# Loading, summing and norming the cross-attention memory in two dead stick-breaking rows

### What does this kernel compute?

```python
D_MODEL, SEQ, N_MEM, XATTN_HEADS = 1024, 1024, 256, 4

h = rms_norm(x, norm_mix[l])
p = h @ w_in[l]                      # 1024 -> 3904 columns, four mixer groups
y_a = rwkv7_mixer(...)               # two halves of channels (0 and 1) in the kernel
y_b = conformer_conv_mixer(...)
y_c = hgrn2_mixer(...)
y_d = stick_breaking_mixer(...)
y = jnp.concatenate([y_a, y_b, y_c, y_d], axis=-1)
x = x + y @ w_out[l]
hx = rms_norm(x, norm_xattn[l])
mn = rms_norm(mem, norm_mem[l])      # the part that the change moves
x = x + memory_cross_attention(hx, mn, wq[l], wk[l], wv[l], wo[l])   # k = mn @ wk, v = mn @ wv
return rms_norm(x, norm_final)
```

### Which lines change?

The memory is loaded in two halves into rows 0 and 2 of `B` (`S_K`, `S_V`), which stick-breaking attention uses until its second half's output (`sbo 1`). Each half is squared into `raw`, which the token shift uses, and summed into `xm`; `m` stages up to the norm no longer wait for the last split projection. `mhi 0`, the copy into `mem_hi`, waits for it. A memory projection's first four pieces wait for the first half of `mem_lo` only, and the weights of the first three memory tiles wait for the projection that used their slot before. The order of tiles, of stages and of loads is new. The rows of `TILE_ORDER`, `MERGE` and `LOADS` that the diff replaces are a new deal of the same tiles, with two stages of kind `m` more.

```diff
--- before.py
+++ after.py
@@ -64,24 +64,25 @@
 EXP_SET = "natural_log_exp_and_others"
 SIG_SET = "sigmoid_and_others"
 TILE_ORDER = (
-    ('s', 0, 'q'), ('rw', 0, 'r'), ('rw', 0, 'v'), ('rw', 1, 'r'), ('rw', 1, 'gate'), ('s', 0, 'v'), ('rw', 1, 'v'), ('cv', 0, 'glu'), ('cv', 0, 'gate'),
-    ('cv', 1, 'glu'), ('s', 0, 'gate'), ('rw', 0, 'gate'), ('cv', 1, 'gate'), ('s', 1, 'gate'), ('s', 1, 'v'), ('s', 1, 'k'), ('s', 1, 'q'),
+    ('s', 0, 'q'), ('rw', 0, 'r'), ('rw', 0, 'v'), ('rw', 1, 'r'), ('rw', 1, 'gate'), ('s', 0, 'v'), ('rw', 1, 'v'), ('cv', 0, 'glu'), ('cv', 1, 'glu'),
+    ('cv', 0, 'gate'), ('s', 0, 'gate'), ('rw', 0, 'gate'), ('s', 1, 'gate'), ('cv', 1, 'gate'), ('s', 1, 'v'), ('s', 1, 'k'), ('s', 1, 'q'),
     ('cv', 1, 'val'), ('cv', 0, 'val'), ('h', 0, 'gate'), ('h', 1, 'q'), ('h', 0, 'q'), ('h', 0, 'f'), ('h', 0, 'i'), ('h', 1, 'gate'), ('h', 1, 'f'),
     ('h', 1, 'i'), ('mk', 0), ('mk', 4), ('mk', 3), ('mk', 1), ('mk', 7), ('mk', 2), ('mk', 5), ('mv', 0), ('mk', 6), ('mv', 1), ('mv', 2), ('mv', 3),
 )
 TILE_KINDS = FIRST_TILES + TILE_ORDER
 
 MERGE = (
...
-
-LOADS = "S L4 S L2 S L5 S2 L S L S2 L5 S L3 M2 O4 L8 X L5 E"
...
+
+LOADS = "S L3 S L4 S L5 S2 L2 S L6 S3 M L M O4 L8 X L5 E"
 
 
 def sb_units():
@@ -227,12 +228,14 @@
         step(stick, ("sbo", i), proj("s", i, "gate"))
 
     mem = []
-    step(mem, ("msq",), *[proj(*t) for t in TILE_ORDER if not unsplit(t)])
-    step(mem, ("msum",))
+    whole = [t for t in FIRST_TILES + TILE_ORDER if not unsplit(t)]
+    for q in range(2):
+        step(mem, ("msq", q), ("sbo", 1))
+        step(mem, ("msum", q))
     step(mem, ("mrs",))
     for q in range(2):
         step(mem, ("mnorm", q))
-    step(mem, ("mhi", 0))
+    step(mem, ("mhi", 0), *[proj(*t) for t in whole[len(FIRST_TILES):]])
     for q in range(2):
         step(mem, ("mlo", q))
         if q == 0:
@@ -241,7 +244,7 @@
     users = [(t, p) for t in TILE_ORDER if of_memory(t) for p in weight_parts(t)]
     split = []
     for n, (t, p) in enumerate(users):
-        slot = [proj(*users[n - SPLIT_SLOTS][0])] if n >= SPLIT_SLOTS else [("msq",)]
+        slot = [proj(*users[n - SPLIT_SLOTS][0])] if n >= SPLIT_SLOTS else [proj(*whole[n - SPLIT_SLOTS])]
         step(split, ("mws",) + t + (p,), *slot, *raw_needs(t, p))
 
     tail = []
@@ -275,13 +278,13 @@
     return [("proj",) + XW + (0,)] + [("proj",) + t + (h,) for t in FIRST_TILES for h in range(2)]
 
 
-def piece_needs(kind):
+def piece_needs(kind, k):
 
     if kind[:2] == ("s", 1) and kind[2] in "kv":
         return [("sbo", 0)]
     if kind[0] == "h" and kind[2] in "fi":
         return [("sbo", 1) if kind[1] else ("rfin", 0)]
-    return [("mlo", 1)] + [("mws",) + kind + (p,) for p in weight_parts(kind)] if of_memory(kind) else (
+    return [("mlo", int(k >= KT // 2))] + [("mws",) + kind + (p,) for p in weight_parts(kind)] if of_memory(kind) else (
         raw_needs(kind) if unsplit(kind) else [])
 
 
@@ -300,7 +303,7 @@
                 put(*chains[turn[0]].pop(0))
                 continue
             kind, h, k = pieces.pop(0)
-            put(("piece",) + kind + (h, k), piece_needs(kind))
+            put(("piece",) + kind + (h, k), piece_needs(kind, k))
             if k == max(k for _, k in piece_list(kind)):
                 put(("proj",) + kind + (min(h, 1),))
     assert not pieces and not any(chains.values())
@@ -707,8 +710,9 @@
         def bonus(p):
             return A[:, rr[p], 2 * P:3 * P]
 
-        mem_raw, mem_sq = vals[:, :, :].rearrange("p m (k n) -> p (m k) n", n=M), keysT[:, :, :]
-        mem_sum, mem_rs = (wraw[:, 0, 2 * i:2 * i + 2, :].rearrange("p k n -> p (k n)") for i in range(2))
+        mem_raw = [B[:, i, :].rearrange("p (k n) -> p k n", n=M) for i in (S_K, S_V)]
+        mem_sq = raw[:, 0:T].rearrange("p (k n) -> p k n", n=M)
+        mem_sum, mem_rs = (xm[:, i * M:(i + 1) * M] for i in range(2))
 
         def flat(ap):
             return ap.rearrange("p k t -> p (k t)")
@@ -778,9 +782,8 @@
 
             def load_mem(q):
                 if q == 0:
-                    tile_done(sp, split_kinds[-1])
-                half = slice(q * KT // 2, (q + 1) * KT // 2)
-                sp.dma_start(mem_raw[:, half, :], mem[:, q * D:(q + 1) * D].rearrange("p (k m) -> p k m", m=M)).then_inc(sem("mem_loaded"), 16)
+                    so.rd_open(sp, ("o", 1))
+                sp.dma_start(mem_raw[q], mem[:, q * D:(q + 1) * D].rearrange("p (k m) -> p k m", m=M)).then_inc(sem(f"mem_loaded{q}"), 16)
 
             def load_out(n):
                 if n == 0:
@@ -798,6 +801,7 @@
                 sp.wait_ge(sem("shift_done"), len(shift_list))
                 rw.rd_open(sp, ("a", 1, 1))
                 sp.wait_ge(sem("h_done"), 2)
+                sp.wait_ge(sem("mem_lo"), 2)
                 load_matrix(wq_sb, wq, "wq")
                 load_matrix(wo_sb, wo, "wo")
 
@@ -856,7 +860,7 @@
                 so.pe_post(mm(bank, B[:, X_ONES, 0:P], B[:, X_ACC, hs(h)], start=True, stop=True), ("ss", h))
 
             def mrs():
-                pe.wait_ge(sem("mem_sum"), 1)
+                pe.wait_ge(sem("mem_sum"), 2)
                 bank = rw.pe_open(pe, ("mrs",))
                 rw.pe_post(mm(bank[:, 0:M], negone, mem_sum, start=True, stop=True), ("mrs",))
 
@@ -865,8 +869,9 @@
                 key = kind + (h,)
                 if k == 0:
                     pj.pe_open(pe, key)
-                    pe.wait_ge(sem("mem_lo"), 2)
                     pe.wait_ge(sem("mw_split"), mem_parts.index((kind, weight_parts(kind)[-1])) + 1)
+                if k % (KT // 2) == 0:
+                    pe.wait_ge(sem("mem_lo"), 1 if k == 0 else 2)
                 bank, of = pj.bank(key), split_slot(kind)
                 if kind[0] == "mk":
                     a, b, out = (whi[:, of, k, :], wlo[:, of, k, :]), (mem_hi[:, k, :], mem_lo[:, k, :]), bank[:, 0:M]
@@ -1393,21 +1398,26 @@
                 so.rd_done(act, av(rs[:, hs(h)], bank, ACT.Ln, bias=eps_ap(RMS_EPS)), ("ss", h))
                 exp(rs[:, hs(h)], rs[:, hs(h)], scale=-0.5, name="rs_ready")
 
-            def msq():
-                act.wait_ge(sem("mem_loaded"), 32)
-                done(act, av(mem_sq, mem_raw, ACT.Square), "mem_sq")
-                for k in range(KT):
-                    done(act, av(mem_raw[:, k, :], mem_raw[:, k, :], ACT.Identity, scale=c0("mg", k)), "mem_gained")
+            def msq(q):
+                act.wait_ge(sem(f"mem_loaded{q}"), 16)
+                if q == 0:
+                    act.wait_ge(sem("shift_done"), len(shift_list))
+                    rw.rd_open(act, ("a", 1, 1))
+                else:
+                    act.wait_ge(sem("mem_sum"), 1)
+                done(act, av(mem_sq, mem_raw[q], ACT.Square), "mem_sq")
+                for k in range(KT // 2):
+                    done(act, av(mem_raw[q][:, k, :], mem_raw[q][:, k, :], ACT.Identity, scale=c0("mg", q * KT // 2 + k)), "mem_gained")
 
             def mrs():
-                act.wait_ge(sem("mem_sum"), 1)
                 copy_out(rw, ("mrs",), mem_rs, func=ACT.Ln, scale=-1.0 / D, bias=eps_ap(RMS_EPS))
                 exp(mem_rs, mem_rs, scale=-0.5, name="mem_rs")
 
             def mhi(q):
                 half = slice(q * KT // 2, (q + 1) * KT // 2)
+                tile_done(act, split_kinds[-1])
                 act.wait_ge(sem("mem_normed"), q + 1)
-                done(act, nc.scalar.copy(mem_hi[:, half, :], mem_raw[:, half, :]), "mem_hi")
+                done(act, nc.scalar.copy(mem_hi[:, half, :], mem_raw[q]), "mem_hi")
 
             def mws(*a):
                 kind, part = tuple(a[:-1]), a[-1]
@@ -1721,26 +1731,25 @@
                     stt(h_own[:, k, :], A[:, k, T - OW:T], c0("gx", k), rs[:, T - OW:T], MUL, MUL,
                         "own_ready" if k == KT - 1 else "dve_step")
 
-            def msum():
-                dve.wait_ge(sem("mem_sq"), 1)
-                for n in (4, 2, 1):
-                    to, of = mem_sq[:, 0:n, :], mem_sq[:, n:2 * n, :]
-                    if n > 1:
-                        tt(to, to, of, ADD)
-                    else:
-                        tt(mem_sum, mem_sq[:, 0, :], mem_sq[:, 1, :], ADD, "mem_sum")
+            def msum(q):
+                dve.wait_ge(sem("mem_sq"), q + 1)
+                tt(mem_sq[:, 0:2, :], mem_sq[:, 0:2, :], mem_sq[:, 2:4, :], ADD)
+                if q == 0:
+                    tt(mem_sum, mem_sq[:, 0, :], mem_sq[:, 1, :], ADD, "mem_sum")
+                else:
+                    tt(mem_sum, mem_sum, mem_sq[:, 0, :], ADD)
+                    tt(mem_sum, mem_sum, mem_sq[:, 1, :], ADD, "mem_sum")
 
             def mnorm(q):
-                half = slice(q * KT // 2, (q + 1) * KT // 2)
-                dve.wait_ge(sem("mem_gained"), KT)
+                dve.wait_ge(sem("mem_gained"), (q + 1) * KT // 2)
                 dve.wait_ge(sem("mem_rs"), 1)
                 each = mem_rs.unsqueeze(1).broadcast_to([P, KT // 2, M])
```

(4 more changed lines are left out.)

### Where does the old version spend its time?

One profiled execution on the slowest core, in us unless ns is written; L12 is line 12 of the kernel. 1 busy time (PEld: TensorE's weight loads), 2 busy tenths in 40 slices (PEclk: granted clock), 3 DMA queues, 4 the chain that ended last, 5 costly groups with the idle time before them and its releaser, 6 DMA issues.

```text
span 452.7 us, 11137 instructions; the slowest of 8 cores (448.6 to 452.7 us)
## 1 busy us (share of the span) xinstructions
PE 410.6 (91%) x4666; PEld 320.5 (71%) x4666; DVE 273.1 (60%) x509; ACT 198.7 (44%) x351; POOL 57.0 (13%) x55
## 2 busy tenths in 40 slices
PE   1999999998989899899999999798559999999994
PEld 0566776867778777668987878665349988489951
DVE  2894588988983435333886767756597876311202
ACT  3750415558584223005854426313588565231312
POOL 2940042030003600211004000000000000000000
PEclk9999998999999999999999999989669999999999
DMA  7694040400043600304600001001943585991001
GB/s 196 185 249 172 1 122 19 140 1 0 1 141 122 186 26 3 96 1 132 195 2 3 3 4 50 3 1 18 321 173 96 189 277 162 293 352 77 1 0 46
DMA packets 13009, 45.95 MB, mean 102 GB/s; under 512 B 1568, under 2 KB 1696, under 8 KB 11424
## 3 DMA queue, kind: packets, MB, share of 16 engines
q1 hardware_dynamic: 12960, 45.25, 31.9%
HBM read 44.72 MB, written 0.52 MB: 100 GB/s over the span
## 4 chain that ended last, share of the span: by engine, by line
PE 73%; DVE 12%; ACT 9%; issue 3%; DMA 2%; SPq 0%; DVEq 0%; ACTq 0%
PE bank L903 9%; PE bank L905 7%; PE bank L904 7%; PE units L931 6%; PE bank L919 6%; ACT A L1363 5%; PE units L1329 3%; PE units L1247 3%; PE bank L879 3%; PE bank L931 2%; DVE A L1667 2%; PE bank L880 2%; PE bank L881 2%; DMA A<-in_x 2%; PE units L848 2%
## 5 line engine op out<-in xcount | busy, mean ns | idle before, releaser
L903 PE MATMUL bank<-act_hi,whi 128*128 128x512 f32 x168 | 75.7, 451 | 0.3 <-DVE yT L1794 0.3
L905 PE MATMUL bank<-act_hi,wlo 128*128 128x512 f32 x168 | 67.8, 404 | 0.0
L904 PE MATMUL bank<-act_lo,whi 128*128 128x512 f32 x168 | 67.6, 402 | 0.0
L1363 ACT ACTIVATE A<-A 128x64 f32<-128x64 f32 (+4 forms) x78 | 46.6, 598 | 36.1 <-DVE A L1667 22.4
L931 PE MATMUL units<-A 64*64 64x64 f32 x1536 | 42.6, 221 | 5.9 <-issue 3.1
L931 PEld LDWEIGHTS units<-A 64*64 64x64 f32 x1536 | 37.6, 134 | 13.5 <-issue 12.4
L919 PE MATMUL bank<-h_own,loose 128*128 128x128 f32 (+1 forms) x288 | 41.2, 288 | 2.3 <-issue 2.3
L903 PEld LDWEIGHTS bank<-act_hi,whi 128*128 128x128 f32 x168 | 32.7, 194 | 14.2 <-issue 5.3
L832 POOL TENSOR_SCALAR whi<-wraw 128x512 fp32r<-128x512 f32 x24 | 18.8, 782 | 188.5 <-PE bank L905 105.3
L919 PEld LDWEIGHTS bank<-h_own,loose 128*128 128x128 f32 x288 | 36.7, 191 | 4.1 <-issue 3.0
L905 PEld LDWEIGHTS bank<-act_hi,wlo 128*128 128x128 f32 x168 | 32.5, 194 | 7.6
(11 more groups left out here) (291 smaller groups left out, 779.6 us busy)
## 6 DMA issues: line engine op xcount, KB each, us to landing
loose<-in_w_tiles SPq DMA_DIRECT2D x34, 512.0 KB, 4.6
wraw<-in_w_tiles SPq DMA_DIRECT2D x24, 256.0 KB, 4.7
A<-in_x SPq DMA_DIRECT2D x8, 512.0 KB, 6.2
w_out_sb<-in_w_out SPq DMA_DIRECT2D x4, 1024.0 KB, 13.7
wq_sb<-in_wq SPq DMA_DIRECT2D x4, 1024.0 KB, 13.1
wo_sb<-in_wo SPq DMA_DIRECT2D x4, 1024.0 KB, 21.7
vals<-in_mem SPq DMA_DIRECT2D x2, 512.0 KB, 6.4
x<-in_own SPq DMA_DIRECT2D x1, 512.0 KB, 7.1
```

Source lines behind the costliest of these rows:

```text
L903: mm(bank, wh, act_hi[:, k, cols], start=k == 0, stop=False)
L904: mm(bank, wh, act_lo[:, k, cols], start=False, stop=False)
L905: ins = mm(bank, wl, act_hi[:, k, cols], start=False, stop=k == KT - 1)
L1363: return nc.scalar.activation(out, in_, func, **kw)
```

### How long did it take before?

| | before |
|---|---|
| median of 3 runs | 456.22 us (453.87 to 456.96) |
| profiled execution, its own time | 454.49 us |
| profiled execution, span of the slowest core | 452.7 us |
| spans of the 8 cores | 448.6 to 452.7 us |
| granted TensorE clock, by core | 0.961 to 0.978 |
| TensorE matmul busy | 410.6 us (91%) |
| VectorE busy | 273.1 us (60%) |
| ScalarE busy | 198.7 us (44%) |
| GpSimd busy | 57.0 us (13%) |
| DMA | 45.95 MB, 102 GB/s mean |

### What happened to the run time?

The edit hardly moved the run time (+0.44%).

| | before | after |
|---|---|---|
| median (20 runs each) | 455.24 us | 457.74 us |
| ratio after to before, with 95% interval | | 1.0044 [1.0024, 1.0064] |
| profiled execution, its own time | 454.49 us | 458.25 us |
| span of the slowest core | 452.7 us | 456.5 us |
| spans of the 8 cores | 448.6 to 452.7 us | 448.5 to 456.5 us |

The kernel became 0.4% slower where 2% faster was forecast.

What follows compares the result with a forecast made beforehand. TensorE was taken to bound the kernel: 9.5 us of idle and 1.9 us of low clock gained, against 2.3 us for cast and low part and 1 us lost, net about 8 to 9 us; forecast 447 us, range 441 to 453.

Steps and rivals of the forecast that it cites:

- TensorE bounds the kernel: Whole kernel: TensorE busy 91% of the span, nine or more tenths of nearly every slice except the stretch the change acts on.
- its idle time in the hollow: Between last split projection (313.7 us) and first memory matmul (337.9): 9.5 us of TensorE idle, claimed to go.
- the norm chain: Behind the last split projection: the memory's load, square, gain (4.29 us of ScalarE) and norm, claimed to leave the 24 us.
- 2.3 us of cast and low part: Behind the last projection: half the cast (1.1 us) and first low part (1.22 us) remain before memory matmuls, partly covered.
- the moved ScalarE and VectorE work: Between the steps of HGRN2's first half: moved work standing in order there, estimated to lose 1 us.
- the dip of the clock: At the end of the dip: 6 us at granted clock 0.69 become about 4.1, so 1.9 us gained.
- the tail: The kernel's end, dense with matmuls: should move up whole; no size of its own given.
- The way to the other side: 290 to 313 us: moved work delays steps feeding TensorE; some 14 us idle, 461 us; slower by over 1%: 0.05.

### Why was the prediction wrong?

**That TensorE bounds the kernel, and that its idle time in the hollow can be had.** The forecast took the 24 us between the last split projection and the first memory matmul, found TensorE idle for 9.5 us of them, and counted nearly all as gain. This is the step that failed. What it called the end of the first recurrence is twelve steps of RWKV-7's second half, with the end of HGRN2's first half among them. The end of the kernel does not follow the first memory matmul. In ten kernels the output projection starts 44.7 to 46.2 us after HGRN2's second gate stage starts on ScalarE, also where 20 pieces of memory matmuls were taken out from between and dealt into the hollow; with those the first memory matmul came 4.9 us behind the last projection instead of about 18 in the changed kernel, and the kernel took 1.0221 of before. In the traces the gate stage stands behind a chain of small steps, TensorE to VectorE and back, of RWKV-7's recurrence and HGRN2's first half, and then behind the casts that split memory and weights into high parts. That chain could be read in the trace of the kernel before: in its last stretch VectorE and ScalarE were the full engines (busy time by stretch, core 3, 10.83 and 11.08 of 12 us, TensorE 5.59), and ScalarE went from its last copy for HGRN2 straight through five casts of memory and weights into the table load ahead of the gate stage.

```profile
324.00:336.00 12.00, 5.59 (x40) 4.48 (x41) 10.83 (x17) 11.08 (x15) 0.00 (x0) 0.64 0.66 215
```

```profile
329.38 1.05 ACT L1416 CAST whi<-loose 128x1024 fp32r<-128x1024 f32 x1
330.45 2.12 ACT L1410 CAST mem_hi<-vals 128x1024 fp32r<-128x1024 f32 x2
332.61 2.12 ACT L1416 CAST whi<-loose 128x1024 fp32r<-128x1024 f32 x2
334.75 1.28 ACT L1361 ACT_TABLE_LOAD   x1
336.04 2.15 ACT L1363 ACTIVATE A<-A 128x1024 f32<-128x1024 f32 x2
```

The Trainium skill, Perfetto Trace Analysis, "Identifying the Most-Contended Engine", says that matmul busy share does not tell how near TensorE is to its peak; no run here measures that. The Trainium skill, Perfetto Trace Analysis, "Optimization Strategy", says that the most-contended engine may change over the time of a kernel. The trace agrees: TensorE is busy 91% of the span, and 5.59 of 12 us here.

**That the norm chain was what filled those 24 us.** Mis-sized. With the memory loaded early, the old order, and the memory's squares, sums, inverse root, gain and norm left out altogether, cores with a granted clock above 0.955 took 447.5 us against 450.2: 2.7 us, where the forecast had about 9 (its terms add up to 8.1). The stretch from the last projection to the gate stage went from 25.4 to 22.6 us. The work overlapped with the recurrence, whose steps follow one another up to 322.3 us without it (core 4) and up to 322.9 us in the kernel before (core 3).

**That 2.3 us of cast and low part would remain behind the last projection.** This did not happen, because it is not what the new order does: of eleven memory stages it puts only the first square ahead; ten stay behind, with seven recurrence steps. The order is written in `MERGE`, and the place of its `m` turns could be counted. The size was off as well: five casts of memory and weights, 5.3 us of ScalarE, stand straight ahead of the gate stage in the kernel before, and with the norm chain left out they still do (324.85 to 330.20 us on one core), where the forecast counted 1.1 us for half of the memory's cast. But the place of the memory stages was not what mattered most. With seven of the eleven, up to the norm, ahead of the last piece and the four of the split right behind it, the kernel took 1.0122 of before; with the same seven ahead in the old order, and the split among the recurrence steps, it took 1.0079. What the splits alone are worth was not measured.

**That the moved ScalarE and VectorE work would cost about 1 us where it goes.** It was mis-sized. Moving it up in the old order made the last projection 8.4 us later (310.0 to 318.4 us) and the stretch behind it 5.2 us shorter. TensorE waited 3.58 us for the memory's sum and 1.69 us for a level of HGRN2 behind the norms. The engines took these stages in the order in which they were dealt, so idle time of ScalarE (10.9 us in one piece) is not free for a stage whose successors on VectorE and TensorE stand ahead of something else.

**That the dip of the clock would go.** It did not: in the hollow of the changed kernel the granted clock is 0.54 from 333 to 342 us, and the memory's matmuls start in it as before. It did go where 20 pieces of the memory's projections were dealt among the recurrence steps: the time lost to the lower clock between the last projection and the gate stage fell from 7.7 to 2.3 us, and that kernel took 1.0221 of before.

**That the tail would move as a whole.** Right: from the output projection to the end it takes 69.3 us before and 69.0 after. The way to the other side that was named, delay of the steps that feed TensorE ahead of the last projection, happened, but the order brought it and not the memory's work: with the new order and the memory loaded late into its old place the last projection ended nearly as late (317.5 against 318.8 us), and so it did with the new order and no norm chain at all (317.5). It was priced at some 14 us of idle time in place of 9.5: TensorE idles 6.1 us from the last projection to the gate stage (11.5 before), and 4.2 us more than before ahead of it.

**The sum that replaces the forecast**, averages of eight cores: the last projection comes 8.3 us later (310.5 to 318.8). Idle time of TensorE ahead of it grew by 4.2 us (21.5 to 25.7), time lost to the lower of its two clocks (1.2 instead of 2.4 GHz) by 2.3 us (2.8 to 5.1), and five recurrence steps with 20 small matmuls moved there. Behind it the gate stage comes 6.7 us sooner (25.4 to 18.7), and the tail is 0.3 us shorter. The net is 1.2 us on the average core. The main cause of the outcome is thus that the norm chain, which the change moves, ran beside the recurrence and HGRN2's steps and was worth only 2.7 us, and that what the new order shortens behind the last projection (6.7 us) it lengthens ahead of it (8.3 us). About half of the measured 0.4% seems to be of another kind: the time is that of the slowest core. In 18 executions of the changed kernel the average core took 451.3 us and the slowest of eight 455.5, with 2.7 us of spread (standard deviation of the cores); in 12 of the kernel before, on another chip, it was 450.3, 453.3 and 2.0 us. Chips differ in this (on a third the kernel before spread by 2.6 us), so it is not shown by that alone; but on the chip of the 12, the new order without the norm chain had 451.7, 456.1 and 3.0 us in six executions. Over the 144 cores of the changed kernel a longer span goes with a lower granted clock (correlation -0.79). What in the new order might widen the spread was not tried; nor was which of its other parts makes up the 6 us of delay that five recurrence steps leave unexplained (put back behind the last projection, they brought it 2.3 us ahead). With the memory loaded early into the dead rows and the old order the ratio was 1.0022 [0.9989, 1.0055], so whether the new order costs anything net, once the load is early, is not settled either.

### What carries over to other kernels?

Before counting an idle stretch of the busiest engine as gain, find which stage the end follows: take the same distance (stage to end) in a few kernels, and see whether it stays when the filler changes. Leaving the suspected work out altogether is the cheapest bound on what moving it can bring; here it gave 0.6% where 2% was forecast. It bounds only what was left out; the splits stayed in. And read from the order itself what stands ahead of what, because a relaxed dependence moves nothing on engines that take their work in the order in which it is dealt: the early load in the old order took 1.0022 of before.

### What did the runs show of the hardware?

- The span of a core went with its granted clock over the execution: in the 18 executions of the changed kernel cores at 0.985 took 446.4 to 448.8 us and one at 0.960 took 458.2 us. So the slowest core, whose time counts, can move while the average core hardly does.
- A step of the recurrence, four 64x64 matmuls and one VectorE operation, repeats every 0.8 to 0.9 us with 0.45 us of TensorE idle in it, and the granted clock falls in a run of such steps: in the kernel with the early load, the old order and no norm chain the four matmuls take 0.33 us at 319.20 us and 0.48 us at 320.82 us, and the granted clock is 1.00 from 311 to 320 us and 0.51 from 320 to 331.
- The table load of ScalarE takes 1.28 us and the next activation starts 1.29 us after its start (334.75 to 336.04 us, core 3 of the kernel before). The Trainium skill, ScalarE: Activation LUTs, "What ACT_TABLE_LOAD costs", adds a drain of about 1.38 us to each switch; no such time shows between these two instructions, nor ahead of the load (the cast before it ends at 334.73 us), and the measurement decides here.
